# Stick-breaking attention: one logarithm for the two keys of a step, scores two steps ahead, and casts moved to ScalarE

## The chip, the cores and the metric

The kernel runs on all 8 cores of one Trainium2 chip, one batch element on each, with no exchange between cores. The metric is the device time of the slowest core in microseconds (us), median of the runs. PE is TensorE, DVE is VectorE, ACT is ScalarE, POOL is GpSimd.

## The reference, cut to what matters

Two layers of a decoder on x (8, 2048, 1024). Each layer is half-step SwiGLU, token mixer, half-step SwiGLU. The mixer of layer 0 is stick-breaking attention with 16 heads of 64; that of layer 1 is an RG-LRU block. The change is in the attention alone:

```python
z = jnp.einsum('bhqd,bhkd->bhqk', q[:, :, t0:L], k[:, :, :L])
mask = s_idx[None, :] < t_idx[:, None]
log_keep = jnp.where(mask, jax.nn.log_sigmoid(-z), 0.0)
later = lax.cumsum(log_keep, axis=3, reverse=True) - log_keep
w = jnp.where(mask, jnp.exp(jax.nn.log_sigmoid(z) + later), 0.0)
outs.append(jnp.einsum('bhqk,bhkd->bhqd', w, v[:, :, :L]))
```

With e = exp(z), log_sigmoid(-z) is -log(1+e). The weight of a key is therefore e times exp of minus the sum of log(1+e) over this key and all later ones.

## The kernel before, in words

**Stages.** Eight FFN runs (RUNS, four per layer) with other work planned beside them; between the second and the third stands `attention()`, one loop on each of PE, ACT and DVE that runs from about 569 to 1308 us of the span. The engines are joined by semaphores only; each runs its own list in a fixed order.

**Steps.** STEPS (line 277) has 160 steps (hg, hp, qc, kp): 4 head groups of 4 heads, 2 head pairs hp in each, 4 blocks qc of 512 queries, and key blocks kp of 256 keys from the last to the first. So each (hg, hp), called a block below, has 20 steps (2, 4, 6 and 8 for the four qc). Keys lie on partitions: 128 even keys (par 0) and 128 odd keys (par 1), and two heads s. The first step of each qc is short: only 256 of its 512 queries see its keys; 32 steps are short, 128 are full.

**A full step i before.** PE makes the scores of the even keys (`z_mm(i, 0)`, line 777) into PSUM banks 0 and 1; ACT takes e = exp (`e_op`, line 1002, 128x1024 for both heads); the same for the odd keys. ACT then takes log(1+e) to bf16 once for the even and once for the odd keys (`sp_op`, line 1024). PE multiplies each by triangular constants (`r_mm`, line 812): "local" with negUI before E is taken, "rest" with negLs after it, 2 heads x 2 parities each, so 8 matmuls. ACT takes E = exp of banks 2 and 3 (`E_op`, line 1034). DVE makes odd = (1+e0)*e1 (`odd_op`, line 1269), which turns the odd key's factor into the pair's, and w = (e0, odd)*E (`w_op`, line 1275, 128x2048). PE sums w times v in bank 7 (`o_mm`, line 820). At the end of a qc DVE copies bank 7 to oT (`o_out`, line 1282).

**Order in a step.** PE: r local(i), o(i-1), z odd(i+1), side work of slot 2i, wait for E(i), r rest(i), z even(i+2), side slot 2i+1. ACT: e even(i+1), E(i), e odd(i+1), the two logarithms of i+1. DVE: odd(i), side slot 2i-1, w(i), side slot 2i.

**Side work.** `side_jobs` (line 285) lists jobs that fill PE: projections q, k and v of the next heads, the output projection wo of a finished pair of head groups, and the adaLN matmuls mod. `side_plan` (line 342) deals them to slots by credit (RATE, line 339, in units of one 512-column matmul) and by a first and a due slot. A q, k, v or wo job is 4 or 8 units, a mod job 6. Their results leave PSUM through DVE (`side`, line 1240): casts of q and k (128x512), casts of v (128x256), residual updates of wo (128x512, `resid`, line 1129) and small adds of mod. The three banks 4 to 6 are used in turn, so a job waits for the result of the third one before it.

**Buffers.** e has 3 buffers of whole steps (line 596), w overwrites half of one, the logarithms have 2 (line 600), and E has one for full steps.

Of the kernel before, what the change touches and what calls it, by code (L numbers as in the profile page):

```python
# [284 lines left out]
def side_jobs():  # L285
# [28 lines left out]
    for hg in range(4):  # L314
        if hg == 2:
            wo(0, NT - 1, 2 * (FIRST[2, 0, 0] + 1), 2 * LAST[2, 0, NT - 1] - 2)
        for t in range(NT):
            qk(hg, 1, t)
            if t % 2 == 0:
                mod(1)  # L320
        if hg < 3:
            for t in range(NT):
                v(hg + 1, t)
                if t % 2 == 0:
                    mod(1)
            for t in range(NT):
                qk(hg + 1, 0, t)
                if t % 2 == 0:
                    mod(1)
        if hg % 2:  # L330
            for t in range(NT - 1):
                wo(hg // 2, t, 2 * (FIRST[hg, 1, t + 1] + 1), 2 * LAST[hg + 1, 0, t] - 2 if hg < 3 else NLOT - 1)
                if t < 2:
                    mod(1)
# [4 lines left out]
RATE = (290, 310, 300, 225)  # L339


def side_plan(jobs):
# [4 lines left out]
    rate = [r / sum(columns[:40]) / 2 for r in RATE]  # L347
    credit = 0.0
    for i in range(-2, NLOT):
        if i >= 0:  # L350
            credit = min(credit + rate[STEPS[i // 2][0]] * columns[i // 2], 8)
# [13 lines left out]
JOB_NO = {job[0]: n for n, job in enumerate(JOBS)}  # L365

JOB_OUT = {"q": "qkv_set", "k": "qkv_set", "v": "qkv_set", "wo": "x_set", "mod": "mod_add"}


def out_event(job):  # L370

    return JOB_OUT[job[0]], job[1:] if job[0] == "mod" else job

# [109 lines left out]
def weight_plan():  # L483
# [15 lines left out]
    for name, queue in queues.items():  # L499
# [18 lines left out]
        "side_mm", "qkv_set", "z_mm", "e_set", "odd_set", "sp_set",  # L518
# [7 lines left out]
def build_once(known):  # L526
# [29 lines left out]
    gelu = sb("gelu", [128, 2, TH], F32)  # L556
    sq = gelu[:, :, :].bitcast(BF16).rearrange("p a (b c) -> p (a b) c", c=512)
    gg = [gelu[:, c, :] for c in range(2)]

# [12 lines left out]
    actT, sg0, sg1 = scratch(("actT", [128, 8, TH], BF16), ("sg0", [128, 512], F32), ("sg1", [128, 512], F32))  # L572
    sgs = [sg0, sg1]
    _, *early = scratch(("run_bytes0", [128, 8 * TH + 2 * 1024], BF16), *[(f"early{i}", [128, SLOT], BF16) for i in range(NEARLY)])
    wslots += early

    run_bytes = ("run_bytes", [128, 8 * TH + 2 * 1024], BF16)
# [8 lines left out]
    def sq_of(l, sub, t):  # L586
# [36 lines left out]
    def tensor_engine(h):  # L623
# [814 lines left out]
```

## Time and profile before

| what | value |
|---|---|
| median of 3 runs | 3031.25 us (3028.73 to 3449.66) |
| the profiled execution | 3031.75 us |
| its span on the slowest core | 3030.2 us (8 cores: 3018.7 to 3030.2) |
| busy over the span | PE 95%, DVE 52%, ACT 50%, POOL 4% |
| the chain that ended last | PE 83%, ACT 7%, issue 4%, DVE 3%, DMA 2% |
| granted clock, mean of each core | 0.984 to 0.991 |

The span goes from the first to the last instruction of a core; the execution's time has 1.5 us around it. The page's first section gives the busy time of each engine, its fourth the chain of work that ended last, its fifth the groups of instructions. A stretch of the trace can be asked for by itself, which is what the rows below are.

### The profile page before, as it was taken

The numbers are of one execution on the slowest core, as the hardware profiler recorded it, in microseconds if no ns is written. First come the engines' busy times: TensorE is split into PE (matmuls) and PEld (weight loads), VectorE is DVE, ScalarE is ACT, GpSimd is POOL, SyncE is SP. The second block draws the span as 40 slices with busy tenths as digits, with TensorE's granted clock in tenths as the row PEclk, the third lists the DMA queues.
The fourth block names the chain that finished last, engine by engine and source line by source line (L and its number), as shares of the span: only waits on it lengthen the run. The fifth ranks groups of instructions, "written<-read, shape, count | busy, mean of one in ns | idle before, by whom it ended". The sixth has DMA issues, their size and how long they took to land.

```text
span 3030.2 us, 41839 instructions; the slowest of 8 cores (3018.7 to 3030.2 us)
## 1 busy us (share of the span) xinstructions
PE 2870.2 (95%) x14768; PEld 1261.3 (42%) x14768; DVE 1562.0 (52%) x1807; ACT 1510.6 (50%) x1827; POOL 113.8 (4%) x219
## 2 busy tenths in 40 slices
PE   3999999899999998889999999999999999999998
PEld 1444444344443432334444444444444444444443
DVE  1323323688889887854233233234655645555324
ACT  3231311699999999954132122126565566545112
POOL 0000000000000000000000000000000000000000
PEclk9999999999999999989999999999999999999999
DMA  9663543033331332023434343533335333244433
GB/s 186 126 126 71 103 84 57 15 63 53 60 71 22 57 63 43 15 42 70 79 71 78 72 77 70 106 71 70 62 56 91 63 70 66 49 75 96 105 72 89
DMA packets 33320, 220.81 MB, mean 73 GB/s; under 512 B 3680, under 2 KB 3808, under 8 KB 11360
## 3 DMA queue, kind: packets, MB, share of 16 engines
q0 software_dynamic: 30960, 201.21, 37.2%
q1 hardware_dynamic: 2160, 16.93, 1.6%
q8 instruction: 127, 2.08, 0.3%
q14 instruction: 73, 0.60, 0.1%
HBM read 410.93 MB, written 8.39 MB: 138 GB/s over the span
## 4 chain that ended last, share of the span: by engine, by line
PE 83%; ACT 7%; issue 4%; DVE 3%; DMA 2%; DVEq 0%; ACTq 0%; POOL 0%; SPq 0%; POOLq 0%
PE bank L627 83%; ACT nrm L888 2%; DMA early<-mod_w 1%; DVE nrm L1125 1%; ACT e_sb L888 1%; ACT hT L888 1%; ACT L888 1%; ACT gelu L888 1%; DVE xT L1130 1%; DMA xT<-x 1%; ACT sp_sb L888 0%; ACT sg L888 0%; DVE onT L1116 0%; ACT ra L888 0%; ACT bank L888 0%
## 5 line engine op out<-in xcount | busy, mean ns | idle before, releaser
L627 PE MATMUL bank<-hT,wslot 128*128 128x512 bf16 x6144 | 1372.1, 381 | 22.8 <-ACT sg L888 17.3
L627 PEld LDWEIGHTS bank<-hT,wslot 128*128 128x128 bf16 x6144 | 594.6, 98 | 759.8 <-issue 71.6
L888 ACT ACTIVATE sg<-bank 128x512 f32<-128x512 f32 x352 | 208.7, 595 | 963.7 <-PE bank L627 963.1
L1228 DVE TENSOR_TENSOR actT<-bank,sg 128x512 bf16<-128x512 f32 x352 | 242.2, 690 | 849.7 <-PE bank L627 645.9
L627 PE MATMUL bank<-actT,wslot 128*128 128x512 bf16 x2816 | 621.1, 380 | 1.2 <-DVE xT L1130 1.1
L1130 DVE SCALAR_TENSOR_TENSOR xT<-bank,gsc,xT 128x512 f32<-128x512 f32 x512 | 378.6, 748 | 309.5 <-PE bank L627 306.2
L627 PEld LDWEIGHTS bank<-actT,wslot 128*128 128x128 bf16 x2816 | 275.3, 98 | 336.7 <-issue 8.9
L888 ACT ACT_TABLE_LOAD x126 | 161.7, 1283 | 155.6 <-PE bank L627 135.6
L1279 DVE TENSOR_TENSOR e_sb<-e_sb,nrm 128x2048 bf16<-128x2048 f32 x87 | 199.4, 2292 | 57.8 <-ACT nrm L888 57.1
L888 ACT ACTIVATE e_sb<-bank 128x1024 f32<-128x1024 f32 x194 | 198.3, 1022 | 18.1 <-PE bank L627 16.2
L888 ACT ACTIVATE hT<-nrm,sm 128x512 bf16<-128x512 f32 x192 | 132.1, 720 | 73.1 <-DVE nrm L1125 73.1
L888 ACT ACTIVATE nrm<-bank 128x1024 f32<-128x1024 f32 (+1 forms) x156 | 147.8, 948 | 23.3 <-PE bank L627 17.5
L888 ACT ACTIVATE gelu<-xT 128x1024 bf16<-128x1024 f32 x108 | 110.9, 1048 | 94.2 <-DVE xT L1130 57.1
L1125 DVE SCALAR_TENSOR_TENSOR nrm<-xT,Asc,nrm 128x512 f32<-128x512 f32 x192 | 135.4, 747 | 41.4 <-ACT nrm L888 29.4
L627 PE MATMUL bank<-nrm,cbf 128*128 128x512 bf16 x512 | 137.5, 379 | 14.0 <-ACT nrm L888 12.3
L627 PE MATMUL bank<-sp_sb,cbf 128*128 128x512 bf16 (+1 forms) x640 | 140.5, 337 | 9.5 <-ACT sp_sb L888 6.6
L1272 DVE SCALAR_TENSOR_TENSOR e_sb<-e_sb 128x1024 f32<-128x1024 f32 (+1 forms) x107 | 119.9, 1120 | 20.1 <-ACT nrm L888 10.7
L627 PE MATMUL bank<-qT,kT 64*128 64x512 bf16 (+1 forms) x640 | 112.8, 363 | 14.7 <-ACT e_sb L888 8.4
L888 ACT ACTIVATE gelu<-bank 128x1024 f32<-128x1024 f32 (+1 forms) x134 | 118.2, 895 | 9.7 <-PE bank L627 8.5
L888 ACT ACTIVATE nrm<-e_sb 128x1024 bf16<-128x1024 f32 x108 | 108.0, 1054 | 0.0
L1279 DVE TENSOR_TENSOR gelu<-gelu,nrm 128x2048 bf16<-128x2048 f32 x41 | 94.0, 2292 | 25.1 <-ACT nrm L888 24.5
L627 PE MATMUL bank<-gelu,cbf 128*128 128x512 bf16 x216 | 57.5, 406 | 39.9 <-DMA cbf<-consts 25.8
(86 smaller groups left out, 1898.5 us busy)
## 6 DMA issues: line engine op xcount, KB each, us to landing
wslot<-ffn_w_gu POOLq DMA_DIRECT2D x88, 1024.0 KB, 7.9
wslot<-ffn_w_down POOLq DMA_DIRECT2D x32, 1024.0 KB, 7.8
wslot<-mod_w POOLq DMA_DIRECT2D x24, 1024.0 KB, 7.9
early<-mod_w POOLq DMA_DIRECT2D x12, 1024.0 KB, 17.1
wslot<-ffn_w_down POOLq DMA_DIRECT2D x16, 768.0 KB, 6.3
xT<-x SPq DMA_DIRECT2D x4, 2048.0 KB, 16.3
out<-onT SPq DMA_DIRECT2D x6, 1024.0 KB, 4.4
wxb<-lru_w_in POOLq DMA_DIRECT2D x10, 512.0 KB, 5.7
```

The source lines that it names most:

```text
L627: return h.matmul(out, lhsT=lhsT, rhs=rhs, start=first, stop=final, skip_group_check=skip)
L888: h.activation(out=out, in_=in_, func=func, **kw).then_inc(sig[name].sem, sig[name].mark(key))
L1125: done(h.scalar_tensor_tensor(out=ntmp[k % 2][:], in0=xT[:, t, k, :], scalar=Asc[l][:, sub * KD + k:sub * KD + k + 1], in1=inv[i % 2][:], ...
L1130: done(h.scalar_tensor_tensor(out=xT[:, t, o, :], in0=banks[b][:], scalar=gsc[l][:, sub * KD + o:sub * KD + o + 1], in1=xT[:, t, o, :], op ...
L1228: done(h.tensor_tensor(out=actT[:, 2 * pu + cc, cols(t)], in0=banks[2 + n % 2][:], in1=sgs[n % 2][:], op=ALU.mult), "act_set", (*run, n))
L1272: done(h.scalar_tensor_tensor(out=e_sb[i % 3][:, 1, :, c:512], in0=e_sb[i % 3][:, 0, :, c:512], scalar=1.0, in1=e_sb[i % 3][:, 1, :, c:512 ...
L1279: done(h.tensor_tensor(out=w_sb[i % 3][:, :, :, c:512], in0=e_sb[i % 3][:, :, :, c:512], in1=E_of(i).unsqueeze(1).broadcast_to([128, 2, 2, ...
```

## The change

For the two keys of a pair, log(1+e0)+log(1+e1) = log(1+e0+(1+e0)*e1) = log(1+e0+odd). So DVE makes odd as soon as e is there, and then a new sum = e0+odd (`sum_op`, 128x1024 in f32, 128x512 in short steps), ACT takes one logarithm of it in place of two, and PE multiplies one product per head in place of two. e and the scores run two steps ahead of E instead of one; e has 4 buffers for the even and 3 for the odd keys, freed by o(i-4) and w(i-3). Casts of q, k, v (all but those ahead of the loop) and of oT go from DVE to ACT. v has its own buffers by head pair, and the side plan has new rates per block and another order. In the FFN stages only addresses change (gelu is allotted with actT).

Cut to its core:

```diff
-            jobs.append((("v", hg, tb), ("v", hg), 1, 4, 2 * (FIRST[hg - 1, 0, 0] + 1) if hg else -2, late if hg or t > 1 else t - 2))
+            jobs.append((("v", hg, tb), ("v", hg), 1, 4, 2 * (FIRST[hg - 1, 1, 0] + 1) if hg else -2, late if hg or t > 1 else t - 2))
...
-RATE = (290, 310, 300, 225)
+RATE = ((155, 145), (125, 170), (170, 145), (125, 140))
...
+    def e_of(i, par):
+        return e_half[:, 4 + i % 3 if par else i % 4, :].rearrange("p (s c) -> p s c", s=2)
...
+    sum_buf = [sp_sb[:, :].bitcast(F32), nrm[:, 2:4, :].rearrange("p a c -> p (a c)")]
...
-            def r_mm(i, m, par, part):
+            def r_mm(i, m, part):
+                c = first_col(*STEPS[i][2:])
                 for s in range(2):
-                    ins = mm(banks[2 + s][:, c:512], m, sp_of(i)[:, par, s, :], fresh, True, skip=True)
-                ins.then_inc(sig["r_mm"].sem, sig["r_mm"].mark((i, part, par)))
+                    ins = mm(banks[2 + s][:, c:512], m, sp_of(i)[:, s, :], short(i) and part == "local", True, skip=True)
+                ins.then_inc(sig["r_mm"].sem, sig["r_mm"].mark((i, part)))
...
+            z_first(0)
+            z_first(1)
+            z_mm(1, 1)
+            z_first(2)
             for i in range(last + 1):
-                for par in range(2):
-                    q.wait_ge(sig["sp_set"], (i, 1 if short(i) else par))
-                    r_mm(i, negUI, par, "local")
-                if short(i):
-                    z_mm(i + 1, 1)
+                q.wait_ge(sig["sp_set"], i)
+                r_mm(i, negUI, "local")
                 if i > 0:
                     o_mm(i - 1)
-                if i + 1 <= last and not short(i) and not short(i + 1):
-                    z_mm(i + 1, 1)
+                if i + 2 <= last and not short(i + 2):
+                    z_mm(i + 2, 1)
                 side(2 * i)
                 q.wait_ge(sig["E_set"], i)
                 if i != LAST[STEPS[i][:3]]:
-                    for par in range(2):
-                        r_mm(i, negLs, par, "rest")
...
+                    r_mm(i, negLs, "rest")
+                if i + 3 <= last:
+                    z_first(i + 3)
                 side(2 * i + 1)
...
             def e_op(i, par):
                 q.wait_ge(sig["z_mm"], (i, par))
-                if i >= 3:
-                    q.wait_ge(sig["o_mm"], i - 3)
-                act(e_sb[i % 3][:, par, :, :], pairs[0][:, :, :], AF.Exp, "e_set", (i, par), scale=0.125)
+                if par == 0 and i >= 4:
+                    q.wait_ge(sig["o_mm"], i - 4)
+                if par == 1 and i >= 3:
+                    q.wait_ge(sig["w_set"], i - 3)
+                act(e_of(i, par), pairs[0][:, :, :], AF.Exp, "e_set", (i, par), scale=0.125)
...
+            def sp_op(i):
+                q.wait_ge(sig["sum_set"], i)
+                act(sp_of(i), sum_of(i), AF.Ln, "sp_set", i, bias=1.0, scale=1.0)
...
+            for i in range(last + 1):
+                if i + 2 <= last:
+                    e_first(i + 2)
+                E_op(i)
+                if i + 2 <= last and not short(i + 2):
+                    e_op(i + 2, 1)
+                if i > 0 and i - 1 == LAST[STEPS[i - 1][:3]]:
+                    o_out(i - 1)
+                if i > 0:
+                    side(2 * i - 1)
+                side(2 * i)
+                if i < last:
+                    sp_op(i + 1)
...
             def odd_op(i):
                 c = first_col(*STEPS[i][2:])
-                q.wait_ge(sig["sp_set"], (i, 1))
...
+                q.wait_ge(sig["e_set"], (i, 1))
+                e0, e1 = [e_of(i, par)[:, :, c:512] for par in range(2)]
+                done(h.scalar_tensor_tensor(out=e1, in0=e0, scalar=1.0, in1=e1, op0=ALU.add, op1=ALU.mult), "odd_set", i)
+
+            def sum_op(i):
+                c = first_col(*STEPS[i][2:])
+                q.wait_ge(sig["odd_set"], i)
+                if i >= 2:
+                    q.wait_ge(sig["r_mm"], sp_reader(i - 2))
+                    if short(i - 2):
+                        q.wait_ge(sig["w_set"], i - 2)
+                done(h.tensor_tensor(out=sum_of(i), in0=e_of(i, 0)[:, :, c:512], in1=e_of(i, 1)[:, :, c:512], op=ALU.add), "sum_set", i)
...
+            odd_op(0)
+            sum_op(0)
+            for i in range(last + 1):
+                if i < last:
+                    odd_op(i + 1)
+                    sum_op(i + 1)
                 if i > 0:
                     side(2 * i - 1)
                 w_op(i)
                 side(2 * i)
```

## Rows read from the trace of the kernel before

**Rows 1.** The chain that ended last, inside the attention loop, by line.
```profile
by line: PE bank L627 77.0%; issue 7.7%; ACT nrm L888 5.6%; ACT e_sb L888 5.5%; ACT gelu L888 2.0%; ACT sp_sb L888 1.9%; ACTq L69 0.3%
```

**Rows 2.** Window of the loop: us; busy PE, PEld, DVE, ACT, POOL; clock; DMA; GB/s.
```profile
571.40:1307.70 736.30, 699.50 (x4530) 283.66 (x4530) 614.10 (x545) 688.00 (x734) 19.53 (x37) 1.00 0.26 47
```

**Rows 3.** Windows: blocks (0,0), (1,1), (3,0) and (3,1), same columns.
```profile
572.13:664.63 92.50, 88.30 (x550) 36.53 (x550) 73.74 (x64) 86.43 (x94) 2.11 (x4) 1.00 0.23 41
...
849.20:941.71 92.51, 90.61 (x576) 35.19 (x575) 80.11 (x72) 86.41 (x93) 2.64 (x5) 1.00 0.30 56
...
1127.22:1217.25 90.03, 76.95 (x456) 26.48 (x456) 70.94 (x56) 85.79 (x93) 1.59 (x3) 1.00 0.26 48
1217.25:1307.70 90.45, 82.70 (x474) 29.07 (x474) 79.76 (x69) 83.17 (x90) 1.05 (x2) 0.98 0.13 24
```

**Rows 4.** Groups in the loop: matmuls on the logarithms; busy us, mean ns, idle before.
```profile
L627 PE MATMUL bank<-nrm,cbf 128*128 128x512 bf16 x510 | 136.9, 379 | 13.6 <-ACT nrm L888 12.0
...
L627 PE MATMUL bank<-sp_sb,cbf 128*128 128x512 bf16 x384 | 101.5, 378 | 8.4 <-ACT sp_sb L888 6.2 <-ACT nrm L888 1.8
...
L627 PE MATMUL bank<-sp_sb,cbf 128*128 128x256 bf16 x256 | 39.0, 275 | 1.1 <-ACT sp_sb L888 0.4
```

**Rows 5.** Timeline of PE in a full step: start us, length us, instructions.
```profile
912.07 0.62 PE L627 MATMUL bank<-e_sb,vv 128*64 128x512 bf16 x4
912.62 0.39 PE L627 MATMUL bank<-qT,kT 64*128 64x512 bf16 x2
912.94 1.04 PE L627 MATMUL bank<-oT,wslot 128*128 128x512 bf16 x4
913.82 1.03 PE L627 MATMUL bank<-sp_sb,cbf 128*128 128x512 bf16 x4
```

**Rows 6.** Timeline of ACT inside block (3,0).
```profile
1191.53 1.02 ACT L888 ACTIVATE e_sb<-bank 128x1024 f32<-128x1024 f32 x1
1192.43 2.00 ACT L888 ACTIVATE nrm<-e_sb 128x1024 bf16<-128x1024 f32 x2
...
1196.25 1.02 ACT L888 ACTIVATE e_sb<-bank 128x1024 f32<-128x1024 f32 x1
```

**Rows 7.** Timeline of DVE around a short step.
```profile
903.68 0.68 DVE L1272 SCALAR_TENSOR_TENSOR e_sb<-e_sb 128x512 f32<-128x512 f32 x1
904.33 0.69 DVE L1287 CAST oT<-bank 128x512 bf16<-128x512 f32 x1
...
905.60 1.21 DVE L1279 TENSOR_TENSOR e_sb<-e_sb,sp_sb 128x1024 bf16<-128x1024 f32 x1
906.73 0.74 DVE L1130 SCALAR_TENSOR_TENSOR xT<-bank,gsc,xT 128x512 f32<-128x512 f32 x1
907.39 1.21 DVE L1272 SCALAR_TENSOR_TENSOR e_sb<-e_sb 128x1024 f32<-128x1024 f32 x1
908.77 2.29 DVE L1279 TENSOR_TENSOR e_sb<-e_sb,nrm 128x2048 bf16<-128x2048 f32 x1 [0.16 <-DVE e_sb L1272]
910.98 0.75 DVE L1130 SCALAR_TENSOR_TENSOR xT<-bank,gsc,xT 128x512 f32<-128x512 f32 x1
```

**Rows 8.** Timeline of DVE in the LRU stage: operations that depend on the one before.
```profile
2104.88 4.06 DVE L1157 SCALAR_TENSOR_TENSOR xc<-xbp,sm,xc 128x1024 f32<-128x1024 f32 x3
...
2110.91 2.35 DVE L1175 TENSOR_TENSOR_SCAN nrm<-ra,hlast,ib 128x1024 f32<-128x1024 f32 x1 [0.24 <-DVE ib L1170]
```

**Rows 9.** Groups in the loop: casts of v and q on DVE.
```profile
L1252 DVE CAST vv<-bank 128x256 bf16<-128x256 f32 x56 | 23.0, 416 | 0.0
...
L1263 DVE CAST qT<-bank 128x512 bf16<-128x512 f32 x30 | 20.5, 683 | 0.1
```

**Rows 10.** Timeline of ACT in the LRU stage: a Copy (xbp) between other functions.
```profile
2099.71 1.06 ACT L888 ACTIVATE nrm<-nrm 128x1024 f32<-128x1024 f32 x1
2100.67 0.58 ACT L888 ACTIVATE xbp<-bank 128x512 f32<-128x512 f32 x1
```

**Rows 11.** The page's DMA issues: size of one, us to landing.
```profile
wslot<-mod_w POOLq DMA_DIRECT2D x24, 1024.0 KB, 7.9
```

More of the change, by code:

```diff
@@ L318, in side_jobs @@
             qk(hg, 1, t)
-            if t % 2 == 0:
-                mod(1)
+            mod((0, 2, 0, 2)[hg])
+            if t == 0:
+                mod(1 - hg % 2)
         if hg < 3:
@@ L323, in side_jobs @@
                 v(hg + 1, t)
[L324 to L325 removed]
+            mod(1 - hg % 2)
             for t in range(NT):
                 qk(hg + 1, 0, t)
[L328 to L329 removed]
         if hg % 2:
@@ L346, in side_plan @@
     columns = [512 - first_col(qc, kp) for hg, hp, qc, kp in STEPS]
-    rate = [r / sum(columns[:40]) / 2 for r in RATE]
+    rate = [[r / sum(columns[:20]) / 2 for r in two] for two in RATE]
     credit = 0.0
@@ L1039, in E_op, with side, o_out @@
                 act(E_of(i), pairs[1][:, :, c:512], AF.Exp, "E_set", i)
+            def side(i):
+                for n, p, last_part in SIDE[i]:
+                    job = JOBS[n][0]
+                    kind, b = job[0], 4 + n % 3
+                    if not last_part or kind in ("wo", "mod"):
+                        continue
+                    q.wait_ge(sig["side_mm"], job)
+                    hg = job[1]
+                    if kind == "v":
+                        if hg > 0:
+                            q.wait_ge(sig["o_mm"], LAST[hg - 1, 0, NT - 1])
+                        act(vv[:, 0:2 + hg % 2:1 + hg % 2, job[2], :], banks[b][:, 0:256].rearrange("p (a c) -> p a c", a=2),
+                            AF.Copy, "qkv_act", job)
+                        continue
+                    hp, t = job[2:]
+                    if hg > 0:
+                        q.wait_ge(sig["z_mm"], (LAST[hg - 1, hp, NT - 1], 1))
+                    if kind == "q":
+                        act(qT[:, hp, cols(t)], banks[b], AF.Copy, "qkv_act", job)
+                    else:
+                        act(kT[:, hp, cols(t)].rearrange("p (a r j) -> p a r j", a=2, r=2),
+                            banks[b].rearrange("p (a j r) -> p a r j", a=2, r=2), AF.Copy, "qkv_act", job)
+            def o_out(i):
+                hg, hp, qc, kp = STEPS[i]
+                q.wait_ge(sig["o_mm"], i)
+                if hg > 1:
+                    q.wait_ge(sig["side_mm"], ("wo", 0, KD - 1, qc))
+                act(oT[:, hg % 2 * 2 + hp, cols(qc)], banks[7], AF.Copy, "o_set", (hg, hp, qc))
             for k in range(KD):
@@ L1294, in attention @@
             side(-1)
-            for i in range(len(STEPS)):
-                odd_op(i)
-                if i > 0 and i - 1 == LAST[STEPS[i - 1][:3]]:
-                    o_out(i - 1)
+            last = len(STEPS) - 1
+            odd_op(0)
[4 more added lines that the diff above has]
+                    sum_op(i + 1)
                 if i > 0:
```

174 lines of the change are left out of this document (75 added, 99 removed).

## The prediction

> **What bounds the kernel now.** I read the page first, then the chain of waits inside the attention loop, because the change leaves everything outside it alone. The chain lies on PE for 77% [rows 1]. Then the windows: in the 736.3 us from the first odd to the last w, PE is busy 699.5 (95%), ACT 688.0 (93%), DVE 614.1 (83%), and the clock is at its upper level, 2.4 GHz [rows 2]. So two engines stand at their limit together, and the third has 122 us of room. The blocks show it again: (0,0) and (1,1), with PE 95 to 98% busy, take 92.5 us; block (3,0), with so little side work that PE is busy only 77 of 90, still takes 90.0, with ACT busy 85.8 [rows 3]. There ACT runs without a gap: from one e to the same e of the next step 4.72 us, five operations of about 0.94 [rows 6]. What follows: relief of PE alone would give 2 us a block; relief of ACT and PE together gives what DVE allows.
>
> **What PE loses.** Matmuls on the logarithms are 640 on sp_sb (384 and 256) and 510 on nrm, in truth 512 as two records are missing: 1152, of which 256 have 256 columns [rows 4]. Half go: 448 of 512 columns and 128 of 256. Four matmuls of 512 columns take 0.88 us to the next start [rows 5], 0.22 each; the short ones I put at half. That is 448 x 0.22 + 128 x 0.11 = 113 us. PE would be busy 699.5 - 113 = 587. Scores and masks keep their number; their column limit was of no effect in full steps.
>
> **What ACT loses and gains.** 128 full steps lose a logarithm at 0.95 (two of them 2.00, or 1.90 to the next start [rows 6]): 122 us. 32 short ones shrink from 1024 to 512 elements, 0.43 each by the same slope: 14. It gains 60 casts of q and k at about 0.5 (a Copy from PSUM of 128x512 takes 0.58 [rows 10], less 0.1 of overlap), 56 of v at 0.3, 32 of oT at 0.5: 63 us. 688 - 136 + 63 = 615. A Copy behind another function costs no table load: xbp starts before the operation ahead of it is over [rows 10].
>
> **What DVE gains, and this decides.** It loses 60 casts of q and k (0.68), 56 of v (0.42 [rows 9]) and 32 of oT (0.69 [rows 7]), and gains 160 sums. The trace has no such sum, but it has the same kind of operation on the same number of f32 elements: the w of a short step, 128x1024, is 1.21 us, 1.13 to the next start [rows 7]. Two things are unlike: w writes bf16 and the sum writes f32, but odd, which writes f32, also takes 1.21. So I see no price other than 1.13 to 1.21.
>
> The sum waits for odd, made just before on the same engine, and such a pair doesn't overlap. Bounds: an independent operation starts 0.07 to 0.08 before the end of the one ahead (907.39 after 906.73 + 0.74); the chained convolution taps make 4.06 for three of 1.28, 0.11 after the end; a w that waited for its odd, 0.16 after; the scan behind its product 0.24 after [rows 7, 8]. I take 0.16, since it is the same odd in the same loop.
>
> The Trainium skill (VectorE: DVE Perf Modes, "The DRAIN you can't avoid") says that a semaphore between chained operations costs nothing beyond the flush that every operation pays. By that the pair would take 0.23 us less than I count; it is the second rival below. The gaps in rows 7 and 8 speak against it.
>
> All of DVE's loop, start to start:
> - full step: odd to sum 1.21 + 0.16 = 1.37; sum to w 1.13; w 2.21 (908.77 to 910.98): 4.71. Times 128: 603.
> - short step: odd 0.68 + 0.16 = 0.84; sum 0.62 (0.69 less 0.07); half w 1.13: 2.59. Times 32: 83.
> - residual updates: wo of pair 0 has 32 jobs and of pair 1 24 in the loop, 56 x 0.66 (906.73 to 907.39) = 37. 24 mod additions, 2 to 3 us.
>
> Sum 726 us. So DVE becomes the bound: 726 against PE 587 and ACT 615. A block without wo has 16 x 4.71 + 4 x 2.59 = 85.7 us on DVE, against 92.5 now [rows 3]. But wo is not spread evenly. I counted the new plan by its own rules: 9 wo jobs fall into block (1,1), 23 into (2,0), 24 into (3,1), so these have 92, 101 and 102 us on DVE alone where (1,1) and (3,1) now take 92.5 and 90.5. Before, 16, 16 and 24 stood there beside an engine with room. Their 37 us were hidden; now they are on the path. That is why the gain is given back.
>
> **What comes on top.** At the start odd no longer waits for a logarithm of 1.05, so DVE starts 1.1 earlier. But the second step's e comes only after PE and ACT have made two more score groups, while DVE has a short odd and sum to do: about 3 us idle. In short steps even the present loop loses time where no engine is full: block (3,0) takes 90.0, of which 16 full steps are 75.5, so four short ones take 3.6 each, though ACT's own work in one is only 2.4 (0.92 + 0.95 + 0.5): 1.2 us lost. The cause is the round from logarithm over PE to E and w. It runs one step deeper now, so I take half, 0.6 x 32 = 19; bounds 0 and 1.2 (38 us). In full steps I take no wait, for this reason: from the end of one w, the round is o 0.7, scores 0.3, one side group 0.9, a cast on ACT 0.8, logarithm 1.05, r 0.6, E 1.2, w 2.5 (each with 0.15 to 0.2 for the semaphore): 8.1 us. It spans two steps, in which DVE is full for 9.4, so 1.3 are spare.
>
> Sum: 726 + 3 + 19 = 748 against 736.3 now, less 1.1 for the earlier start: +11. After the last w, oT goes through ACT, 0.58 in place of 0.69: nothing. Weight loads: more mod jobs stand behind one another in blocks (1,0) and (3,0), but a load lands in 7.9 us [rows 11], less than two steps, and three slots take turns: nothing; if one came late, side work would wait, for which PE has 160 us of room in all. The casts that now stand in ACT's queue wait for side matmuls, and the next logarithm stands behind them; that is in the round above.
>
> The profiled execution then goes from 3031.75 to 3043 us; it lies 0.5 us above the median, so I predict **3043 us**, own range 3028 to 3060.
>
> **Rivals.**
> - *PE's 113 us come back* (2% chance). It is what one reads from the chain and the busy share: the loop at 587 us of PE with the present 37 us idle, 2920 to 2930 us. It takes a DVE that is not full, against 726 us of work. Even a sum at half its price would take off only 128 x 0.6 + 32 x 0.3 = 86 us and give 2957. Faster than 2971 (2%) only here.
> - *The dependent pair costs nothing extra* (12%). Then 160 x 0.23 = 37 us less, 3006. The rows at 0.11 to 0.24 speak against it. Here also belongs a gap of 0.11 with no loss in short steps: 8 + 19 less, 3016.
> - *Short steps lose as much as now or more* (16%). 38 in place of 19, and a gap of 0.24 (+13): 3062 to 3075. For it: the block (3,0). Against: e and the scores stand a step further ahead.
> - *The round binds, slower than before by over 2%* (8%). The place: the logarithm of i+1, which stands on ACT behind two casts whose side matmuls stand on PE behind o(i-1), which waits for w(i-1). It decides once the round is above 9.4 us in two steps, that is if each of its seven hand-overs costs 0.2 more than I take, or where the slot ahead of E holds three side groups (+0.9 for each above one). By the plan only 13 of 160 such slots hold two or more, so a mere deep slot costs under 10 us. If it binds everywhere by 0.4 us a step, +64: 3107. Against it: ACT fills block (3,0) to the last tenth with a shallower queue [rows 6].
> - The forecast itself: 62%.
>
> **Numbers.** The range that leaves out under 2 in 10: 3008 to 3085. It takes in the second rival's upper part, the gap from 0.11 to 0.24 and the short steps at 0 to 1.2, and some wait in full steps. Faster by over 2% (the size that a measurement of this kernel tells from no change) 2%, within 2% 90%, slower 8%.
>
> **What would show it.** In the profile after: 576 matmuls on the logarithms; 160 logarithms in the loop; a new group of sums, 128 of 1.21 to 1.22 us and 32 of 0.69; DVE busy about 700 of 748 us in the loop with the idle time ahead of sum on odd; PE about 79% and ACT about 82%. Blocks without wo 87 to 90 us, (2,0) and (3,1) above 100. In the list of waits ACT and PE wait for DVE, and DVE's largest wait is for its own odd. Wrong if DVE waits for E in full steps (the round), if sums take another time than w of the same size, or if blocks with wo are no longer than the others.

## The result, and the profile after

The changed kernel takes 3054.4 us at the median of six runs (3049.4 at best), against 3030.6 before. The ratio is 1.0074, 95% interval 1.0056 to 1.0091: slower by 0.7%, which is inside the 2% that count as no change. The forecast was 3043. The profiled execution went from 3031.75 to 3049.97 us; 3043 had been forecast for it. Two of the six runs, before as after, were in a slower state at a lower clock (3158.8 and 3487.1 us after): ratios, and the times in the table below, go by the others, whose median here is 3052.1.

I read it in the order of the prediction. First the window of the loop, from the first odd to the end of the last w, on core 4, the slowest of the profiled run (columns as in [rows 2]):

```profile
566.89:1329.20 762.31, 625.42 (x3891) 241.11 (x3958) 703.93 (x560) 624.62 (x754) 19.54 (x37) 0.93 0.26 45
```

The loop went from 736.3 us [rows 2] to 762.3; core 4 itself had 736.3 before too. PE is busy for 625 of it (82%, 95% before), ACT for 625 (82%, 93%), DVE for 704 (92%, 83%). Both old limits got what the change promised, and the loop is longer. PE's mean clock, 1.00 before, is 0.93. (67 records of matmuls are missing in this window, so PE's busy time is somewhat higher than 625; e9 and e11 below, with all of them, have 632 and 636.)

The windows of blocks (0,0), (1,1), (2,0), (3,0) and (3,1):

```profile
575.02:668.10 93.08, 79.52 (x440) 30.11 (x448) 82.50 (x60) 79.48 (x101) 2.11 (x4) 0.92 0.20 35
847.60:944.45 96.85, 84.53 (x478) 35.67 (x487) 87.89 (x69) 80.54 (x105) 1.05 (x2) 0.96 0.10 17
944.45:1047.48 103.03, 82.58 (x436) 28.56 (x442) 99.30 (x86) 77.28 (x90) 1.58 (x3) 0.98 0.10 17
1137.02:1226.61 89.59, 74.12 (x567) 27.18 (x574) 83.69 (x69) 76.74 (x89) 4.75 (x9) 0.87 0.65 113
1226.61:1329.20 102.59, 75.55 (x446) 25.89 (x454) 96.76 (x86) 70.01 (x76) 2.11 (x4) 0.85 0.22 40
```

A block without wo takes 89.4 to 93.1 us, (0,0) the longest. (2,0) and (3,1), with 24 wo results each on DVE, take 103.0 and 102.6, and there DVE is busy for 99.3 and 96.8: they are as long as DVE's work. Beside [rows 3], (3,1) grew by 12 us and (3,0) and (0,0) not at all.

The groups in the loop that changed (busy us, mean ns, idle before and its releasers):

```profile
L1334 DVE TENSOR_TENSOR e_half<-e_half,nrm 128x2048 bf16<-128x2048 f32 x128 | 292.6, 2286 | 19.9 <-ACT nrm L906 19.1
L1319 DVE SCALAR_TENSOR_TENSOR e_half<-e_half 128x1024 f32<-128x1024 f32 x128 | 155.7, 1217 | 4.2 <-ACT e_half L906 4.0
L1328 DVE TENSOR_TENSOR nrm<-e_half 128x1024 f32<-128x1024 f32 x80 | 98.0, 1225 | 14.8 <-DVE e_half L1319 14.2 <-PE bank L643 0.5
L643 PE MATMUL bank<-nrm,cbf 128*128 128x512 bf16 x228 | 76.4, 409 | 40.2 <-ACT nrm L906 36.8 <-issue 1.8
L1328 DVE TENSOR_TENSOR sp_sb<-e_half 128x1024 f32<-128x1024 f32 x48 | 58.8, 1225 | 10.6 <-DVE e_half L1319 9.1 <-PE bank L643 1.5
L1328 DVE TENSOR_TENSOR sp_sb<-e_half 128x512 f32<-128x512 f32 x32 | 22.1, 692 | 6.0 <-DVE e_half L1319 5.4 <-PE bank L643 0.5
L906 ACT ACTIVATE vv<-bank 128x256 bf16<-128x256 f32 x56 | 19.8, 390 | 3.8 <-PE bank L643 3.8
L906 ACT ACTIVATE qT<-bank 128x512 bf16<-128x512 f32 x30 | 18.0, 599 | 2.0 <-PE bank L643 2.0
```

The new sums are 160: 128 of 1.225 us and 32 of 0.692. In front of 151 of them stands a wait for DVE's own odd. A step of block (3,1) on DVE shows how the engine fills up:

```profile
1308.12 1.21 DVE L1319 SCALAR_TENSOR_TENSOR e_half<-e_half 128x1024 f32<-128x1024 f32 x1
1309.51 1.23 DVE L1328 TENSOR_TENSOR nrm<-e_half 128x1024 f32<-128x1024 f32 x1 [0.17 <-DVE e_half L1319]
1310.65 0.75 DVE L1178 SCALAR_TENSOR_TENSOR xT<-bank,gsc,xT 128x512 f32<-128x512 f32 x1
1311.31 2.28 DVE L1334 TENSOR_TENSOR e_half<-e_half,nrm 128x2048 bf16<-128x2048 f32 x1
1313.51 0.74 DVE L1178 SCALAR_TENSOR_TENSOR xT<-bank,gsc,xT 128x512 f32<-128x512 f32 x1
1314.17 1.22 DVE L1319 SCALAR_TENSOR_TENSOR e_half<-e_half 128x1024 f32<-128x1024 f32 x1
```

From one odd to the next 6.05 us, and no gap but the 0.17 of the dependent pair. The waits in the loop (us in total, times, longest):

```profile
PE bank L643 <- ACT nrm L906: 43.7, 56, 1.7
PE bank L643 <- ACT e_half L906: 41.2, 54, 2.5
ACT e_half L906 <- PE bank L643: 40.5, 73, 2.2
PE bank L643 <- DVE e_half L1334: 27.5, 47, 1.5
ACT e_half L906 <- DVE e_half L1334: 22.6, 24, 2.0
ACT nrm L906 <- DVE nrm L1328: 20.0, 25, 2.2
DVE e_half L1334 <- ACT nrm L906: 19.1, 26, 2.0
...
DVE sp_sb L1328 <- DVE e_half L1319: 14.5, 73, 0.2
...
DVE nrm L1328 <- DVE e_half L1319: 14.2, 78, 0.5
...
DVE e_half L1319 <- ACT e_half L906: 5.6, 2, 4.0
...
DVE e_half L1334 <- ACT sp_sb L906: 2.8, 3, 1.5
```

PE and ACT wait 40 us for each other, which is idle time of engines with 137 us to spare. DVE has the least idle time. Of the 762.3 us it is busy for 703.9 and stands 28.7 in dependent pairs, 21.9 waiting for E (19.1 + 2.8), 4.0 for e of the second step, 2.5 for PE's banks and 1.3 in shorter gaps. (The list has 5.6 for e, but 1.6 of it lies before the first odd.) Such a sum closes for every engine, as busy and idle time make the window, so it doesn't show which engine sets the end. What it does show is how little of DVE's time hangs on others: 28.4 us, where PE and ACT are idle for 137 each.

Where w waits for E matters too. A query block qc begins with its short step. w of block (1,1) in the second qc, and of the short step behind it:

```profile
859.28 1.23 DVE L1334 TENSOR_TENSOR e_half<-e_half,sp_sb 128x1024 bf16<-128x1024 f32 x1 [1.51 <-ACT sp_sb L906]
864.18 2.29 DVE L1334 TENSOR_TENSOR e_half<-e_half,nrm 128x2048 bf16<-128x2048 f32 x1 [0.87 <-ACT nrm L906]
868.92 2.28 DVE L1334 TENSOR_TENSOR e_half<-e_half,nrm 128x2048 bf16<-128x2048 f32 x1
873.44 2.29 DVE L1334 TENSOR_TENSOR e_half<-e_half,nrm 128x2048 bf16<-128x2048 f32 x1 [0.77 <-ACT nrm L906]
878.19 1.22 DVE L1334 TENSOR_TENSOR e_half<-e_half,sp_sb 128x1024 bf16<-128x1024 f32 x1
```

So it is in the whole loop. Of the 21.9 us, 2.8 stand in short steps, 12.4 in the step behind one, 2.2 in the second behind one and 4.5 in the last step of a qc. In the 48 steps between (the fourth or a later one of its qc, but not its last; "middle steps" below) w never waits for E.

In the chain of waits PE fell from 77% [rows 1] to 31%:

```profile
by line: PE bank L643 31.0%; issue 17.1%; DVE e_half L1334 16.9%; ACT e_half L906 8.6%; ACT nrm L906 8.3%; DVE e_half L1319 7.7%; DVE nrm L1328 3.5%; DVE xT L1178 2.5%; DVE sp_sb L1328 1.4%; ACT oT L906 0.8%; DVEq L69 0.5%; ACT kT L906 0.5%
```

The chain does not lie on DVE alone: it goes over to another engine at each wait of DVE, and follows that engine back for a while. How near that other limit is, only experiments could tell.

### The profile page after: what moved, and what is told of

The parts are those of the page before. It is cut to its first block, busy times and chain, and to the rows that moved or that the text cites. A ratio compares the mean times of both kernels' runs of the same rounds, so it can differ in the third digit from the quotient of the medians.

```text
span 3048.4 us, 40350 instructions; the slowest of 8 cores (3042.3 to 3048.4 us)
## 1 busy us (share of the span) xinstructions
PE 2778.9 (91%) x13924; PEld 1216.8 (40%) x14192; DVE 1649.3 (54%) x1819; ACT 1446.5 (47%) x1847; POOL 113.9 (4%) x219
## 4 chain that ended last, share of the span: by engine, by line
PE 71%; DVE 11%; ACT 9%; issue 7%; DMA 2%; DVEq 0%; ACTq 0%; POOL 0%; SPq 0%; POOLq 0%
PE bank L643 71%; DVE e_half L1334 4%; ACT nrm L906 2%; ACT e_half L906 2%; DVE e_half L1319 2%; DVE nrm L1173 1%; DMA early<-mod_w 1%; DVE xT L1178 1%; ACT hT L906 1%; ACT L906 1%; DVE nrm L1328 1%; DMA xT<-x 1%; ACT sg L906 0%; DVE sp_sb L1328 0%; ACT gelu L906 0%
## 5 line engine op out<-in xcount | busy, mean ns | idle before, releaser
L906 ACT ACTIVATE e_half<-bank 128x1024 f32<-128x1024 f32 x288 | 294.6, 1023 | 71.3 <-PE bank L643 45.6
L1334 DVE TENSOR_TENSOR e_half<-e_half,nrm 128x2048 bf16<-128x2048 f32 x128 | 292.6, 2286 | 19.9 <-ACT nrm L906 19.1
L1319 DVE SCALAR_TENSOR_TENSOR e_half<-e_half 128x1024 f32<-128x1024 f32 (+1 forms) x160 | 177.6, 1110 | 5.8 <-ACT e_half L906 5.6
L643 PE MATMUL bank<-qT,kT 64*128 64x512 bf16 (+1 forms) x640 | 119.6, 384 | 42.8 <-ACT e_half L906 41.2
L643 PE MATMUL bank<-e_half,vv 128*64 128x512 bf16 (+1 forms) x640 | 99.5, 390 | 30.4 <-DVE e_half L1334 29.9
L906 ACT ACTIVATE nrm<-nrm 128x1024 bf16<-128x1024 f32 (+1 forms) x100 | 105.9, 1059 | 21.1 <-DVE nrm L1328 20.0
L643 PE MATMUL bank<-nrm,cbf 128*128 128x512 bf16 x228 | 76.4, 409 | 40.2 <-ACT nrm L906 36.8
L1328 DVE TENSOR_TENSOR nrm<-e_half 128x1024 f32<-128x1024 f32 x80 | 98.0, 1225 | 14.8 <-DVE e_half L1319 14.2
L643 PE MATMUL bank<-sp_sb,cbf 128*128 128x512 bf16 (+1 forms) x312 | 84.7, 353 | 20.3 <-ACT sp_sb L906 10.9
L643 PEld LDWEIGHTS bank<-qT,kT 64*128 64x128 bf16 x640 | 32.0, 94 | 159.1 <-issue 159.1
```

The lines of the kernel that those rows point to most:

```text
L643: return h.matmul(out, lhsT=lhsT, rhs=rhs, start=first, stop=final, skip_group_check=skip)
L906: h.activation(out=out, in_=in_, func=func, **kw).then_inc(sig[name].sem, sig[name].mark(key))
L1319: done(h.scalar_tensor_tensor(out=e1, in0=e0, scalar=1.0, in1=e1, op0=ALU.add, op1=ALU.mult), "odd_set", i)
L1328: done(h.tensor_tensor(out=sum_of(i), in0=e_of(i, 0)[:, :, c:512], in1=e_of(i, 1)[:, :, c:512], op=ALU.add), "sum_set", i)
L1334: done(h.tensor_tensor(out=w_of(i)[:, :, :, c:512], in0=e_both(i)[:, :, :, c:512], in1=E_of(i).unsqueeze(1).broadcast_to([128, 2, 2, 512 - ...
```

## The experiments

My theory was that of the prediction: DVE's work sets the loop, so work taken off DVE comes back as time. The rivals: the round from the logarithm over r, E and w back to ACT and PE; the uneven wo jobs; PE's lower clock. Each kernel below is the changed one with one edit. The loop's numbers are us on the slowest core of the profiled run, each from the window row and the list of waits; "w for E" is what w waited for E.

| kernel | loop | DVE busy | ACT busy | PE busy | clock | w for E | time | ratio to before (95%) |
|---|---|---|---|---|---|---|---|---|
| changed | 762.3 | 703.9 | 624.6 | 625.4 | 0.93 | 21.9 | 3052.1 | 1.0074 (1.0056 to 1.0091) |
| e1 | 706.8 | 535.1 | 619.6 | 618.9 | 0.94 | 165.0 | 2993.5 (one run) | - |
| e2 | 745.6 | 692.8 | 623.5 | 622.7 | 0.92 | 46.2 | 3031.5 | - |
| e3 | 772.3 | 705.4 | 631.8 | 662.0 | 0.96 | 29.8 | 3064.8 | 1.0117 (1.0093 to 1.0141) |
| e4 | 821.4 | 775.2 | 577.4 | 651.2 | 0.91 | 7.7 | 3112.4 | 1.0274 (1.0249 to 1.0299) |
| e5 | 769.9 | 705.0 | 624.5 | 640.6 | 0.92 | 26.8 | 3060.6 | 1.0087 (1.0054 to 1.0120) |
| e6 | 777.1 | 683.6 | 638.2 | 648.9 | 0.93 | 53.3 | 3069.6 | - |
| e7 | 791.4 | 657.1 | 662.5 | 664.9 | 0.93 | 82.2 | 3080.2 | 1.0148 (1.0075 to 1.0221) |
| e8 | 797.0 | 638.4 | 675.9 | 674.8 | 0.94 | 102.7 | 3085.4 | 1.0178 (1.0117 to 1.0239) |
| e9 | 760.2 | 703.7 | 623.4 | 631.8 | 0.93 | 19.4 | 3048.6 | 1.0065 (1.0046 to 1.0085) |
| e10 | 761.6 | 703.6 | 621.9 | 627.0 | 0.92 | 20.5 | 3054.8 | 1.0084 (1.0060 to 1.0108) |
| e11 | 761.9 | 704.0 | 621.6 | 635.9 | 0.92 | 21.8 | 3052.3 | 1.0075 (1.0051 to 1.0099) |
| e12 | 699.5 | 535.3 | 616.8 | 605.4 | 0.94 | 157.4 | 2991.5 | 0.9870 (0.9853 to 0.9888) |

(Each time is a median; for e2, e3, e4, e6, e7 and e11 it is that of two runs. For e7 and e8 the interval crosses 2%, so it isn't settled whether they are slower by that much. PE's busy time of the changed kernel, e2, e10 and e12 lacks 67 records.)

**e1: no sum.** The logarithm reads odd alone.

```diff
-                q.wait_ge(sig["sum_set"], i)
-                act(sp_of(i), sum_of(i), AF.Ln, ...)
+                q.wait_ge(sig["odd_set"], i)
+                act(sp_of(i), e_of(i, 1)[:, :, c:512], AF.Ln, ...)
```

> The logarithm is taken of odd alone (1+odd), the sum with e0 is left out, so the scan of the weights isn't the reference's. Theory A (DVE is the bound of the loop): DVE loses 128 x 1.38 + 32 x 0.86 = 204 us of its 762 us loop, more than the 137 us that lie between it and ACT's busy 625, so ACT decides next: loop 640 to 670 us, execution 2935 to 2965. Theory B (the round of waits over ACT and PE, and PE's lower clock of 0.93 in the loop, set the pace, DVE only happens to be full): the round loses only the sum that stands ahead of the logarithm, half or less of the 204 comes back: loop 700 or more, execution 2990 or more.

Measured 2993.5. DVE was freed of 168.8 us of work and all 28.7 of pairs, 197.5 in all, and the loop became shorter by 55.5. The rest turned up as w waiting for E:

```profile
DVE e_half L1339 <- ACT nrm L906: 152.0, 109, 3.9
...
DVE e_half L1339 <- ACT sp_sb L906: 13.0, 16, 2.2
```

That is 143 us more than in the changed kernel. So a second limit stands at about 707 us of loop, with no engine busy above 620 of it. The windows of its blocks (0,1), (1,0), (2,1) and (3,0) show what it is made of:

```profile
668.07:752.24 84.17, 75.26 (x482) 32.31 (x483) 62.43 (x42) 79.82 (x105) 1.58 (x3) 1.00 0.15 25
752.24:841.31 89.07, 75.60 (x576) 27.20 (x574) 63.09 (x49) 76.42 (x89) 4.74 (x9) 0.87 0.57 102
...
1018.51:1102.51 84.00, 75.23 (x482) 32.27 (x483) 62.43 (x42) 79.62 (x106) 1.58 (x3) 1.00 0.17 31
1102.51:1190.62 88.11, 74.87 (x576) 27.25 (x574) 63.10 (x49) 76.05 (x89) 4.75 (x9) 0.87 0.63 112
```

In (0,1) and (2,1) ACT is busy for 79.8 and 79.6 of 84: its own work, casts included, fills them to 95%. In (1,0) and (3,0), where the mod jobs stand, ACT and PE are both at 85% and the clock is 0.87: neither is full, and they wait for each other. How much of that is the lower clock isn't shown.

**e2: the sum without its dependence.** It adds e_0 to itself, so it has the same size and waits for no odd.

```diff
-                q.wait_ge(sig["odd_set"], i)
...
-                ... in0=e_of(i, 0)[:, :, c:512], in1=e_of(i, 1)[:, :, c:512], op=ALU.add
+                ... in0=e_of(i, 0)[:, :, c:512], in1=e_of(i, 0)[:, :, c:512], op=ALU.add
```

> The sum reads e0 twice (2*e0) in place of e0+odd and no longer waits for odd; same operation, same sizes, same place. Only the gap between dependent operations goes (0.17 after the end against 0.08 before it, 0.25 us, seen 160 times). Theory A: 160 x 0.25 = 39 us less, ratio to the changed kernel 0.987, about 3013 us, and so faster than the kernel before. Theory B or a gap that the waits for E would fill again: under 15 us less, 3040 or more.

Measured 3031.5. The same piece of block (3,1) on DVE, odd and sum:

```profile
1290.91 1.23 DVE L1319 SCALAR_TENSOR_TENSOR e_half<-e_half 128x1024 f32<-128x1024 f32 x1
1292.04 1.24 DVE L1327 TENSOR_TENSOR nrm<-e_half 128x1024 f32<-128x1024 f32 x1
```

From odd to sum 1.13 us in place of 1.39: the dependent pair costs 0.26. Over 160 steps DVE was freed of 39.8 us (11.1 busy, since the operations now overlap, and 28.7 of gaps); w waited 24.3 us longer for E, and the loop was shorter by 16.7. Neither theory's number came: 3013 assumed that all of it returns, and the other under 15 us. Two fifths did.

Where it returned is the main finding. Below is the time from w to w, summed by kind of step, on the slowest core (us; 159 such stretches):

| steps | before | changed | e2 | e1 |
|---|---|---|---|---|
| middle, blocks without wo (30) | 146.4 | 142.8 | 136.0 | 134.3 |
| all others of these blocks (69) | 310.6 | 304.9 | 305.5 | 300.2 |
| middle, blocks (1,1), (2,0), (3,1) (18) | 87.9 | 97.9 | 93.7 | 82.6 |
| all others of these blocks (42) | 187.7 | 205.7 | 199.3 | 179.6 |

In the middle steps without wo the 0.26 us of the pair came back nearly whole: 4.76 us a step became 4.53, and 4.48 in e1. In the 69 others, which lie around the short steps, e2 gave nothing on this core and e1, with some 1.4 us less of DVE's work in a full step, 4.7 us in all. (On core 2 of the same runs e2 gave 3.2 us there, 306.1 to 302.9.) There DVE's work doesn't set the pace. In the three blocks with wo it does in good part: e2 returned 10.6 us and e1 41.4 of its 55.5. The table also shows where the changed kernel lost: 28.0 us in these three blocks, against 9.3 won in the other five; the rest of the loop's 26 lies before the first w, where odd and sum of two steps now stand.

**e3: the scores of full steps made twice.** It fills PE's idle time, to see what the clock costs.

```diff
-                for s in range(2):
+                for s in (0, 1, 0, 1):
                     pr = slice(64 * s, 64 * s + 64)
                     ins = mm(banks[s][:, :], ...)
```

> The score matmuls of full steps are made twice (the second overwrites the first with the same values): 128 x 2 pairs at 0.22 to 0.32 us, 56 to 80 us more work on PE, which so is busier and should be granted its upper clock more of the time. Theory A: PE has the room, 3045 to 3060 us, no change that can be measured. Theory B: the round gets 0.2 to 0.3 longer each step: 3075 or more. Theory C (the clock that fell costs the waits for E): clock in the loop from 0.93 to 0.97 or more, and 10 to 20 us less, 3035 to 3045.

The clock rose from 0.93 to 0.96, and the loop by 10.0 us; 3064.8 lies in none of the three ranges. So PE's room takes 512 more matmuls at that price, and a higher clock got nothing back that shows. What the clock alone costs this doesn't separate.

**e4: the casts of q, k, v and oT back on DVE.**

```diff
-        return ("qkv_set" if job in EARLY_JOBS else "qkv_act"), job
+        return "qkv_set", job
...
-                if i > 0:
-                    side(2 * i - 1)
-                side(2 * i)
                 if i < last:
                     sp_op(i + 1)
```

> The casts of q, k, v and of oT go back to DVE, the rest of the change stays. Theory A: DVE gets 60 x 0.61 + 56 x 0.35 + 32 x 0.61 = 76 us more on the path, 3120 to 3135 us, 3% slower than the kernel before; that is then what the casts on ACT are worth. Theory B: DVE's 58 us idle in the loop take most of it, 3070 to 3090.

Measured 3112.4, between the two ranges and nearer the first. DVE's busy time rose by 71.3 us and the loop by 59.1, five sixths of it; w's wait for E fell from 21.9 to 7.7, which is the difference and a little more. In this direction most of the work on DVE is paid.

**e5: wo spread more evenly,** 16, 16 and 24 jobs in place of 9, 23 and 24.

```diff
-RATE = ((155, 145), (125, 170), (170, 145), (125, 140))
+RATE = ((155, 145), (125, 205), (140, 145), (125, 140))
```

> Only the side rates: 16 wo jobs in block (1,1) and 16 in (2,0), as in the kernel before, in place of 9 and 23; everything else is the changed kernel. What the prediction said of the uneven wo jobs can mean two things. Theory A (DVE's sum over the whole loop decides): the blocks even out, (1,1) about 101 and (2,0) about 98 us in place of 97 and 103, and the time stays, 3045 to 3060. Theory D (the unevenness itself costs): 8 us or more less, 3046 or less.

3060.6, no gain but 8 us more. Block (1,1) went from 96.9 to 105.2 us and (2,0) from 103.0 to 99.8: what the one gave, and more, the other took. So the uneven spread isn't what costs. But DVE's total doesn't decide alone either: it rose by 1.1 us and the loop by 7.6. In (1,1), where 14 wo results now stand in place of 8, DVE is busy for 92.3 us and waits 8.7 for E (4.7 in the changed kernel), and PE is busy for 92.3 of 105.2. Why E comes later there stays open.

**e6: half steps back to two logarithms** (one operation of 1024 elements, no sum). Work for ACT and PE in place of DVE.

```diff
+def two(i):
+    return short(i)
...
+                q.wait_ge(sig["e_set"], (i, 1))
+                act(sp_of(i), e_both(i)[:, :, :, 256:512], AF.Ln, ...)
```

> The half steps alone go back to two logarithms (one operation of 128x1024, as before), with no sum and odd made just ahead of w; full steps keep the one logarithm. DVE loses 32 x 0.85 = 27 us, ACT gains 32 x 0.43 = 14, PE 64 matmuls x 2 of 256 columns, 14. Runs so far showed that 39 us less on DVE gave 20 to 23, 204 less gave 61, and 76 more cost 58. Theory E (DVE and the round bind in turns, the round at the short steps): here the round loses odd and sum exactly where w waited for E, so at least 60% of 27: 3025 to 3040. If the round binds elsewhere: under 10 us, 3045 or more.

A clear miss: 3069.6, slower by 17.5 us, though DVE had 20 us less to do. Its w waited 53.3 us for E, and odd 15.8 us for the logarithm (in this form it overwrites what the logarithm reads).

**e7 and e8: two logarithms in 42 of the 128 full steps,** most in the blocks with wo (12 in (3,1), 10 in (2,0), 5 in (1,1)); e8 in the short steps as well.

```diff
+TWO = {(0, 0): 3, (0, 1): 3, (1, 0): 3, (1, 1): 5, (2, 0): 10, (2, 1): 3, (3, 0): 3, (3, 1): 12}
...
-    return i in [full[(2 * k + 1) * 16 // (2 * n)] for k in range(n)]
+    return short(i) or i in [full[(2 * k + 1) * 16 // (2 * n)] for k in range(n)]
```

> 42 of the 128 full steps take two logarithms and no sum, most of them in the blocks where DVE has wo to do: 3, 3, 3, 5, 10, 3, 3 and 12 in the eight blocks. DVE loses 42 x 1.38 = 58 us, ACT gains 40, PE 37. Theory A (DVE alone): 58 less, 2996. Theory E: 50 to 60% of it, and ACT and PE come nearer, 3020 to 3030. Theory B (the round everywhere, as PE and ACT work in it grows): no gain, 3050 or more.

> Both of the last two: two logarithms in the 32 half steps and in the same 42 full steps. DVE 85 us less, ACT 54 more, PE 51 more, so that they stand at about 645, 680 and 675 of the loop. Theory E: the gains add, 3000 to 3015, 0.5 to 1% faster than the kernel before. If ACT and PE are too near their limit, no better than the better of the two.

3080.2 and 3085.4, where the theory of a gain had 3020 to 3030 and 3000 to 3015; e7 lies in the range of the other, 3050 or more. With each step from e6 to e8 DVE is lighter (684, 657, 638 us) and the loop longer (777, 791, 797). In e8 no engine is busy for more than 676 of 797 us. Mixing the two kinds of step is worse than the changed kernel, with one logarithm everywhere, and than the one before, with two everywhere (its order and its casts differ too): w waits 103 us for E. But these kernels add a wait of their own. In a step with two logarithms odd can't start before they have read what it overwrites; it waited 24.8 us for them in e7 and 38.1 in e8. How much of the loss is that, and how much the load of ACT and PE, isn't separated.

**e9, e10, e11: the round itself.** e9 puts the cast of an even slot behind the next logarithm on ACT; e10 gives E two buffers, in bf16; e11 does both.

```diff
                 if i > 0:
                     side(2 * i - 1)
-                side(2 * i)
                 if i < last:
                     sp_op(i + 1)
+                side(2 * i)
...
-        return E_half[i % 2] if short(i) else E_sb[:, :, :]
+        return E_half[i % 2] if short(i) else nrm[:, i % 2, :].bitcast(BF16).rearrange("p (s c) -> p s c", s=2)
...
-                    q.wait_ge(sig["w_set"], i - 2 if short(i - 1) else i - 1)
+                    q.wait_ge(sig["w_set"], i - 2)
```

> On ACT the casts of slot 2i go behind the next logarithm instead of ahead of it; nothing else. They wait for side matmuls that PE makes only after o(i-1) and two scores, and the logarithm of i+1 stood behind them. Theory F (the round over ACT's queue, with the casts in it, makes w wait for E, 22 us in the changed kernel, and is why less work on DVE brings little): w's waits for E fall to 12 us or less and the time to 3038 to 3048. Rival: the casts now stand ahead of the next e and E, and the waits stay or grow, 3050 to 3065.

> Two buffers for E in full steps, each bf16 in half of the present f32 buffer (there is no room for two of f32), so E(i) waits for w(i-2) and no longer for w(i-1). The factor E is so rounded to bf16. Theory G (E and w take turns through the one buffer, ACT stands in E's wait 16 us and in the e behind it 23 us): E comes a DVE operation earlier, w's waits for E under 10 us, time 3030 to 3042. Rival: E's wait for w is only where ACT would idle anyway: 3047 to 3060. If w with a bf16 operand has another duration than 2.29 us it will be seen in the profile.

> Both of the last two. If each shortens another part of the round the gains add: 3025 to 3038, about the kernel before. If DVE's 726 us of work and its gaps between dependent operations are all that is left, the loop cannot be under 740 us, 3030.

All three give the time of the changed kernel, within the intervals, and w waits 19.4, 20.5 and 21.8 us for E, where 12, 10 or less had been hoped for. In e10 E's wait for the last w is gone, and in its place e waits longer for scores:

```profile
ACT e_half L906 <- PE bank L643: 60.6, 102, 2.1
```

against 40.5 in the changed kernel. The wait removed on ACT only moved.

**e12: e1 with both edits of e11.** If the second limit were the casts and the single E, they should help once DVE is light.

> As e1 this leaves the sum and the 1 + e_0 + odd out (the logarithm reads odd alone), and it also has both edits of e11: the cast of an even slot stands behind the next logarithm, and E has two buffers of bf16. In e1 DVE was busy for 535 us of a loop of 707, ACT for 620 and PE for 619, and w waited 165 us for E. Theory A: what then limits the loop is the round logarithm, r, E, w with the casts in ACT's queue ahead of the logarithm and E waiting for the w before; with both out of it the loop is 680 to 697 us and the time 2967 to 2984, and w waits under 145 us for E. Theory B: it is the alternation of PE and ACT at the one pair of score banks (scores, e, scores, e in every step, 1.02 us an e and a hand-over each way), which these edits leave alone: loop 702 to 712 us, time 2989 to 2999.

2991.5, the loop 699.5: 7 us less than in e1, between the two ranges; the time lies in the second one's. By blocks, (0,0), (1,0) and (3,0) won 4.0, 2.6 and 1.3 us (89.9, 86.5 and 86.8), and (0,1) and (2,1), where ACT is full, lost 1.2 and 1.1. So the casts ahead of the logarithm and the single E are a small part of the second limit. What is left, beside ACT's own work, are the waits of both sides at the one pair of score banks:

```profile
PE bank L643 <- ACT e_half L906: 46.3, 66, 1.7
ACT e_half L906 <- PE bank L643: 44.3, 88, 2.7
```

PE can't make the next scores before ACT has read the last, and ACT can't make e before they are there. In e1 these rows were 41.0 and 38.7, in the changed kernel 41.2 and 40.5. They stay about the same while DVE's load changes by 170 us, but a wait that stays isn't thereby the one that binds. The eight PSUM banks are all in use and no experiment gave the scores a second pair; PE's lower clock wasn't removed by itself either. So what makes the second limit is argued and not shown.

No version that I tried beats the kernel before: e1, e2 and e12 compute something else.

## Why the prediction was right, and where it was off

**Right in the main: DVE becomes the bound and the gain on PE and ACT isn't seen.** e4 charges five sixths of DVE's work, and e9 to e11 show that waits removed on ACT bring nothing that can be measured. In the 48 middle steps w never waits; in the blocks without wo they take 4.76 us against 4.71 forecast, and e2 gives nearly all of the pair back there. Around the short steps of these blocks DVE isn't the bound: e2 leaves them as they were.

**Right: where the gain is given back.** "Their 37 us were hidden; now they are on the path": the blocks (1,1), (2,0) and (3,1) took 28.0 us more than before, all others 9.3 less.

**Right: the price of the sum.** 1.13 to 1.21 taken from w of the same size; it is 1.225 long and 1.14 to the next start. The pair odd to sum was taken at 0.16 after the end and shows 0.17, after a short odd 0.24.

**Off in size, each term of the sum.** DVE's work 726 forecast, 733 measured (703.9 busy and 28.7 in pairs). Waits for E 19 forecast, 21.9 measured. They were put in the short steps, and 19.1 of them stand in full ones, where I had taken none; this was one of the signs that I had named for being wrong. But 12.4 of the 21.9 stand in the step just behind a short one and none in a middle step, so the cause, the round at the short steps, had the right place, one step off. The size, 0.6 us a short step, was halfway between two bounds, and that it came so near (0.68) is partly luck. The start 3 forecast, 4.0 measured. Waits of sums for PE's banks and short gaps 0 forecast, 3.8 measured. Together 14 us: 748 became 762. The loop was to start 1.1 us earlier; on core 4 it did by 0.5 (567.4 to 566.9). After the last w core 4 won 3.3 us (span less the end of the loop: 3026.2 - 1303.7 before, 3048.4 - 1329.2 after), which I had not counted. Between the slowest cores of the two profiled runs the difference is 18.2 us where I forecast 11.

**Off: PE at 587 us.** The count was right, 576 matmuls on the logarithms by their weight loads. (The two records said to be missing in [rows 4] are not: that window ended before them, and over the loop there are 512.) The groups show 409 and 399 ns a matmul where [rows 4] have 379 and 378: the clock fell from 1.00 to 0.93, and PE is busy for 625 or somewhat more, 82% of the loop in place of 79%. I had left the clock at the upper level. PE has room for it; whether the lower clock lengthens the waits around the short steps isn't shown.

**Off: ACT's casts.** At 0.60 for q and k and 0.39 for v against 0.5 and 0.3 taken: ACT 625 against 615. It too hides.

**Wrong, if read as a cause: "wo is not spread evenly".** (2,0) and (3,1) came above 100 us as forecast, but e5 spread the jobs and lost 8 us. It is wo on DVE that costs, not its uneven spread. And of the blocks without wo, forecast at 87 to 90 us, (0,0) took 93.1.

**Wrong in size: "8.1 us [...] so 1.3 are spare" in the round.** In the middle steps of blocks without wo e1 needs 4.48 us a step, 8.96 in two, with DVE far from full: so the limit behind DVE stands near 8.96 even without the sum, not at 8.1, and the room under 4.76 a step is 0.56 us in two steps. It is enough for the 0.26 of a pair (e2) but not for the whole sum (e1). Around the short steps of these blocks there is next to none. Over a whole block little is left: e1 runs its blocks without wo in 84 to 94 us with DVE busy for 63 at most, and I had put DVE's own work in such a block of the changed kernel at 85.7. That is why e2 returned 17 of 40 us and e1 56 of 198. My second rival (3006 us, the pair costs nothing) was for that reason also priced wrongly: e2 makes its premise true, and its loop is shorter by 16.7 us, not 37. The rival "the round binds" (3107) had the wrong size: w's waits for E are 21.9 us in all, not 0.4 in each step. Nor is its place borne out, the logarithm behind two casts: moving one of them changed nothing in e9, and in e12 both edits together brought 7 us.

## What to carry over

When two engines stand at their limit and a third is given their work, sum the third one start to start, with its dependent pairs: that sum and the waits beside it gave the new loop within 2% here. Don't forecast what relief of that engine will return by the same sum: measure the loop once with its new work left out, which shows the next limit (here 707 us of loop behind 762). Then look at kinds of step and not at the mean: here DVE set the middle steps and the blocks with wo, and something else the steps around the short ones, where less work on DVE returned almost nothing. And work moved off the fullest engine needn't pay: in e8 DVE was 66 us lighter and the loop 35 longer, with new waits in it.

## What the runs showed of the hardware

**The price of a dependent pair on DVE.** Two operations of 128x1024 without a dependence start 1.13 us apart, the second 0.10 before the end of the first (e2); with one, 1.39 (changed kernel). The Trainium skill (VectorE: DVE Perf Modes, "The DRAIN you can't avoid") has it, from eight tensor_copy in a row, that the semaphore between chained operations costs nothing extra. For these operations, where the second reads what the first wrote, the measurement says 0.26 us a pair, and it decides here.

**PE's clock fell to its lower level inside the loop.** Windows of 6 us inside block (3,0) of the changed kernel:

```profile
1160.00:1166.00 6.00, 4.62 (x27) 1.73 (x26) 5.27 (x4) 5.54 (x9) 0.00 (x0) 1.00 0.94 171
1166.00:1172.00 6.00, 4.64 (x49) 1.91 (x48) 5.76 (x5) 5.97 (x7) 0.53 (x1) 0.93 0.02 4
1172.00:1178.00 6.00, 5.76 (x48) 1.68 (x48) 5.65 (x6) 4.77 (x6) 0.53 (x1) 0.51 0.84 141
1178.00:1184.00 6.00, 6.00 (x34) 2.15 (x32) 5.83 (x6) 5.24 (x7) 0.00 (x0) 1.00 0.99 175
```

and PE's timeline there:

```profile
1166.96 0.59 PE L643 MATMUL bank<-nrm,cbf 128*128 128x512 bf16 x2
...
1170.19 0.55 PE L643 MATMUL bank<-cact,wslot 128*128 128x1 bf16 x16
1171.29 1.01 PE L643 MATMUL bank<-sp_sb,cbf 128*128 128x512 bf16 x2 [0.56 <-ACT sp_sb L906]
```

After a stretch with idle time and matmuls of one column (the mod jobs) the granted clock is 0.51 for 6 us, which is the lower level, 1.2 GHz, and the pair of matmuls on the logarithm takes 1.01 us in place of 0.59. PE is busy for 5.76 us of that stretch, and in the next the clock is 1.00 again. The Trainium skill (TensorE: Matmul & The Clock Gate, "Part 1: The HAM clock gate (the "warmup" mystery)") has it that the throttled state is the default and activity releases it; these rows agree with the release. DVE is busy for 5.76 us in the stretch before, 5.65 in that at the lower clock and 5.83 in the one behind, so the lower clock cost the engine that counts 0.2 us at most there. Over block (3,0) the clock is 0.87, with 256 one-column matmuls in it; before it was 1.00 with 64 [rows 3]. That the one brings the other isn't tested.

**A copy from PSUM is no dearer on ACT:** 128x512 takes 0.599 us there and 0.683 on DVE [rows 9], 128x256 0.390 against 0.416, and the list of the loop's groups has no table load, though logarithms, exponentials and casts take turns on ACT.
